# The first expert of six lanes fixed by its number and its load moved ahead of the routing, with LayerNorm sums of added chunks

**Trace summary.** One profiled execution on the slowest core, in us unless ns is written; L12 is line 12 of the kernel. 1 busy time (PEld: TensorE's weight loads), 2 busy tenths in 40 slices (PEclk: granted clock), 3 DMA queues, 4 the chain that ended last, 5 costly groups with the idle time before them and its releaser, 6 DMA issues.

```text
span 1633.2 us, 21822 instructions
## 1 busy us (share of the span) xinstructions
PE 1493.8 (91%) x8416; PEld 1191.2 (73%) x8416; DVE 718.0 (44%) x975; ACT 363.8 (22%) x458; POOL 286.9 (18%) x175
## 2 busy tenths in 40 slices
PE   4799999999999999988999999999838899799967
PEld 2559999999999999977999999778623333233312
DVE  4631024777433488857332333567731111111128
ACT  3652121222111111121422321333301011011103
POOL 2001212322222223210232232100010010001031
PEclk9799999999999999999999999999859999899978
DMA  9572101121110121200112112533269699997646
GB/s 399 228 264 76 52 27 52 51 77 53 52 51 26 56 73 51 77 26 26 52 51 77 52 51 79 167 106 106 88 246 410 269 417 428 426 382 324 270 191 262
DMA packets 45160, 252.03 MB, mean 154 GB/s; under 512 B 7243, under 2 KB 7243, under 8 KB 30640
## 3 DMA queue, kind: packets, MB, share of 16 engines
q1 hardware_dynamic: 34832, 220.10, 35.9%
q0 software_dynamic: 6400, 17.23, 2.7%
q10 hardware_dynamic: 3888, 14.16, 2.1%
HBM read 284.38 MB, written 36.63 MB: 197 GB/s over the span
## 4 chain that ended last, share of the span: by engine, by line
PE 76%; DVE 6%; DMA 6%; issue 4%; ACT 3%; POOL 2%; SPq 2%; DVEq 0%; ACTq 0%; POOLq 0%
PE ps L687 47%; PE ps L890 10%; PE ps L904 5%; PE ps L768 5%; DMA we<-w_exp 3%; PE ps L673 3%; POOL w_lo L1215 2%; DMA h_f_area<-w_mod 1%; PE ps L874 1%; PE ps L937 1%; ACT S L1034 1%; PE ps L632 1%; ACT w_hi L979 1%; PE ps L740 1%; PE ps L791 1%
## 5 line engine op out<-in xcount | busy, mean ns | idle before, releaser
L1215 POOL TENSOR_TENSOR w_lo<-raw,w_hi 128x1024 fp32r<-128x1024 f32 x92 | 223.1, 2425 | 759.1 <-ACT w_hi L979 688.2
L687 PE MATMUL ps<-h_hi,w_hi 128*128 128x344 f32 x1440 | 307.7, 322 | 14.5 <-POOL w_lo L1215 7.9
L687 PE MATMUL ps<-h_lo,w_hi 128*128 128x344 f32 x1440 | 305.7, 320 | 0.0
L687 PE MATMUL ps<-h_hi,w_lo 128*128 128x344 f32 x1440 | 304.0, 319 | 0.0
L687 PEld LDWEIGHTS ps<-h_hi,w_hi 128*128 128x128 f32 x1440 | 240.9, 188 | 21.3 <-issue 19.9
L687 PEld LDWEIGHTS ps<-h_lo,w_hi 128*128 128x128 f32 x1440 | 243.6, 189 | 0.0
L687 PEld LDWEIGHTS ps<-h_hi,w_lo 128*128 128x128 f32 x1440 | 239.9, 188 | 0.0
L890 PE MATMUL ps<-we,xgT 128*64 128x512 f32 x864 | 199.6, 616 | 23.1 <-issue 23.1
L1391 DVE SCALAR_TENSOR_TENSOR G<-G,sm 128x1024 f32<-128x1024 f32 x120 | 183.8, 1532 | 19.7 <-DVE G L1391 17.7
L890 PEld LDWEIGHTS ps<-we,xgT 128*64 128x64 f32 x864 | 63.2, 141 | 140.7 <-issue 140.7
L979 ACT ACTIVATE w_hi<-raw 128x1024 fp32r<-128x1024 f32 x92 | 97.0, 1056 | 208.5 <-PE ps L687 208.3
(11 more groups left out here) (274 smaller groups left out, 1562.9 us busy)
## 6 DMA issues: line engine op xcount, KB each, us to landing
we<-w_exp SPq DMA_DIRECT2D x54, 2048.0 KB, 14.6
we<-w_exp SPq DMA_DIRECT2D x54, 1024.0 KB, 22.5
raw<-w_gate SPq DMA_DIRECT2D x32, 768.0 KB, 4.8
raw<-w_mix SPq DMA_DIRECT2D x14, 1024.0 KB, 4.8
y_scratch<-yb ACTq DMA_DIRECT2D x27, 512.0 KB, 9.4
h_f_area<-w_mod SPq DMA_DIRECT2D x8, 1024.0 KB, 22.8
m<-w_mod SPq DMA_DIRECT2D x8, 1024.0 KB, 8.9
G<-w_mod SPq DMA_DIRECT2D x8, 1024.0 KB, 6.0
```

Source lines behind the costliest of these rows:

```text
L687: mmi = pe.matmul(ps[:, 3 * s + a, 0:TT], w[:, s, k, :], rr[:, k, a, :], start=(k == 0 and x == 0), stop=(k == nk - 1 and x == 2))
L1215: pool.tensor_tensor(w_lo[:, s, :, :].rearrange("p k n -> p (k n)"), raw[:, s, :], w_hi[:, s, :, :].rearrange("p k n -> p (k n)").bitcast( ...
```

**Old kernel.**

| what | before |
|---|---|
| time of the profiled execution | 1634.93 us |
| its span | 1633.2 us |
| PE, DVE, ACT, POOL busy | 91%, 44%, 22%, 18% of the span |
| granted TensorE clock, mean | 0.96 |
| moved by DMA | 252.03 MB, 154 GB/s over the span |
| LayerNorm sums on PE (L740), first and second | 6.95 and 7.22 us |
| end of the last projection tile, first gathered rows landed | 1168.2 us, 1219.0 us |
| last step's down matmuls end | 1570.8 us |

**Computes.**

```python
yd = jax.nn.silu(_layernorm(dc, d_ln_g, d_ln_b))      # mean and variance over 512 channels
m = sum over 4 branches of sigmoid(gate) * (y_branch @ w_branch)
x = x + g1 * (m @ w_out)
h = rmsnorm(x) * (1 + sc2) + sh2
# 4 groups of 8 experts: the top group, then the top 2 experts in it; 2 x 1032 choices over 32 experts
ys = (silu(xb @ w_eg[e]) * (xb @ w_eu[e])) @ w_ed[e]  # w_eg, w_eu 1024 x 256, w_ed 256 x 1024
y = rmsnorm(x + g2 * (weighted sum of each token's two ys))
```

**Change tried.** Lane p starts with expert p (p = 0 to 5), whatever the counts: its weights need no routing result, so they are loaded from a fixed address. Lane 0's are issued when the last projection matmul is done, those of lanes 1 to 4 after the last tile's normalised rows have been sent to be stored, and lane 5's when the first gather has landed. For that the areas on chip are reordered (G and m before y, so that lanes 0 to 4 lie over areas that are free by then), and `rt` and `in_block` move to other areas. After its own expert's blocks each lane goes on in the row of the other experts' blocks; an expert of the first six without tokens still takes one block. MAX_TURNS goes from 11 to 17, so the table has 102 columns in place of 66, and the loops over turns, whose bodies are skipped past the last turn, have six more rounds; the zeroed scratch grows. The matmul that spreads the expert numbers now comes after the table's. LayerNorm's sums: VectorE adds the four chunks, and one set of ones-matmuls takes the sum.

```diff
-MAX_TURNS = 11
+MAX_TURNS = 17
+BIG = 1024.0
...
-                        sp.dma_start(yd[bass.ds((i + (2 * 3 * MIN_TURNS + gpair)) * HB, HB), :].rearrange("r (a n) -> (r a) n", a=2),
-                                     zeros[:, :]).then_inc(y_zero, 16)
+                        sp.dma_start(yd[bass.ds((i + (3 * MIN_TURNS + gpair)) * P, P), :].rearrange("r (a n) -> r a n", a=2),
+                                     zeros[:, :].unsqueeze(1).to_broadcast([P, 2, 512])).then_inc(y_zero, 16)
...
+            def load_first(place):
+
+                sp.dma_start(we[:, place, 0:GUW], A["w_exp"][place, :, 0:GUW]).then_inc(we_in[place], 16)
+                sp.dma_start(we[:, place, GUW:], A["w_exp"][place, :, GUW:]).then_inc(wd_in[place], 16)
+
             for p in range(TILES):
                 at, n = pos_rows(p)
+                if p == TILES - 1:
+                    sp.wait_ge(o_prod, TILES)
+                    load_first(0)
                 sp.wait_ge(x1_done, p + 1)
...
-            sp.wait_ge(blocks_done, 1)
-            sp.wait_ge(rank_tile, TILES)
...
+            for place in range(1, PLACES - 1):
+                load_first(place)
...
-            ex = [expert(place) for place in range(2)]
-            for place in range(2):
-                load_gate_up(ex[place], place)
-            for place in range(2):
-                load_down(ex[place], place)
-            ex = [expert(place) for place in range(2, PLACES)]
+            for q in range(2):
+                sp.wait_ge(x1_out[q], 16 * (5 - q))
+                sp.wait_ge(h2_out[q], 16 * (5 - q))
+            sp.wait_ge(h2_turned, TILES)
             sp.wait_ge(xg_in[0], 16)
-            load_gate_up(ex[0], 2)
-            sp.wait_ge(xg_in[1], 16)
+            load_first(PLACES - 1)
             sp.wait_ge(blocks_done, 2)
...
@@ ln_sums (PE)
-                for ch in range(KW):
-                    if which == 1:
-                        pe.wait_ge(ln_sq, ch + 1)
-                    elif ch == 0:
-                        pe.wait_ge(ln_in, 1)
-                    for a in range(NT):
-                        rhs = dc[:, ch, a * TT:(a + 1) * TT] if which == 0 else ln_row(ch + 1)[:, a * TT:(a + 1) * TT]
-                        mmi = pe.matmul(ps[:, 3 + a, 0:TT], ones, rhs, start=(ch == 0), stop=(ch == KW - 1))
-                    mmi.then_inc(ln_prod, 1)
+                pe.wait_ge(ln_in, 1 + which)
+                for a in range(NT):
+                    mmi = pe.matmul(ps[:, 3 + a, 0:TT], ones, (ln_row(1) if which else sbf(2))[:, a * TT:(a + 1) * TT],
+                                    start=True, stop=True)
+                mmi.then_inc(ln_prod, 1)
...
@@ DVE, before the first sums
-            dve.engine_nop().then_inc(ln_in, 1)
+            link(tt(sbf(2), dc[:, 0, :], dc[:, 1, :], ADD))
+            link(tt(sbf(2), sbf(2), dc[:, 2, :], ADD))
+            tt(sbf(2), sbf(2), dc[:, 3, :], ADD).then_inc(ln_in, 1)
...
@@ DVE, before the second sums
+                if ch == 1:
+                    for j in range(1, KW):
+                        dve.wait_ge(ln_sq, j + 1)
+                        added = tt(ln_row(1), ln_row(1), ln_row(j + 1), ADD)
...
@@ DVE, the table: before the one-hot comparison
+            begin = nb[:, 0:PLACES]
+            link(ts(begin, begin, 1.0, None, ALU.max))
             link(dve.tensor_tensor_scan(end, ones[:, 0:NE], nb, 0.0, MUL, ADD))
...
+            link(dve.tensor_reduce(rt[:, 31:32], many[:, 0:NE], AXX, ADD))
+            link(dve.tensor_reduce(turns_, rt[:, 31:32 + PLACES], AXX, ALU.max))
...
-            dve.wait_ge(expert_prod, 1)
-            cp(block_e[:, 0:BLOCKS], ps[:, 5, 0:BLOCKS]).then_inc(blocks_done, 1)
...
+            link(tt(over, first.unsqueeze(2).to_broadcast(by_edge), starts.unsqueeze(1).to_broadcast(by_edge), ALU.is_le))
+            link(tt(over, over, begin[:, 1:].unsqueeze(1).to_broadcast(by_edge), MUL))
+            link(dve.tensor_reduce(skip, over, AXX, ADD))
+            link(tt(first, first, skip, SUB))
+            link(ts(skip, first, BIG, -BIG, ALU.is_ge, MUL))
+            link(tt(first, first, skip, ADD))
...
-            stt(slots[:, :], where, float(HB), rest_, MUL, ADD).then_inc(blocks_done, 1)
+            link(stt(slots[:, :], where, float(HB), rest_, MUL, ADD))
+            dve.wait_ge(expert_prod, 1)
+            cp(block_e[:, 0:BLOCKS], ps[:, 5, 0:BLOCKS]).then_inc(blocks_done, 2)
```

More of the change, by code:

```diff
@@ L182, in build @@
             [("below_wo_f32", [P, KD, D], F32), ("wo_f32", [P, KD, D], F32)])
-        y_hi, y_lo, xt, h2, turn, MK, rt, ri, r3, in_place_end = area(
+        G, m_hi = area("area_G", KW * GLW + KW * T, [("G", [P, KW * GLW + KW * T], F32)], [("m_hi", [P, KD, T], F32R)])
+        m, m_lo = area("area_m", KD * T, [("m", [P, KD * T], F32)], [("m_lo", [P, KD, T], F32R)])
+        y_hi, y_lo, xt, h2, turn, MK, ri, r3, in_place_end = area(
             "area_y", 2 * KW * T, [("y_hi", [P, KW * T], F32R), ("y_lo", [P, KW * T], F32R)],
             [("xt", [P, 2, D], F32), ("h2", [P, 2, D], F32), ("turn", [P, 2 * D], F32),
-             ("MK", [P, 3, TILES * NE], F32), ("rt", [P, 152], F32), ("ri", [P, 16], U32), ("r3", [P, R3W], F32),
+             ("MK", [P, 3, TILES * NE], F32), ("ri", [P, 16], U32), ("r3", [P, R3W], F32),
              ("in_place_end", [P, 2, P], F32R)])
@@ L190, in build @@
             "area_raw", 2 * KD * P, [("raw", [P, 2, KD * P], F32)], [("in_place_most", [P, 2 * TILES - 2, P], F32R)])
-        _, mod_const, w_hi, w_lo, rows, before = area(
+        _, mod_const, w_hi, w_lo, rows, before, rt = area(
             "area_w", 4 * KD * P, [("below_mod_const", [P, 2 * KD * P], F32), ("mod_rows_const", [P, 4, 512], F32)],
[L194 to L199, removed]
+            [("w_hi", [P, 2, KD, P], F32R), ("w_lo", [P, 2, KD, P], F32R)], [("rows", [P, 3, D], F32), ("before", [P, TILES + 1, NE], F32), ("rt", [P, 152], F32)])
+        S, in_block = area("area_S", 3 * SW, [("S", [P, 3 * SW], F32)], [("in_block", [P, 2 * TILES, BLOCKS], F32R)])
         zeros = tensor("zeros", [P, 512])
-        m, m_lo = area("area_m", KD * T, [("m", [P, KD * T], F32)], [("m_lo", [P, KD, T], F32R)])
         ps = ctx.enter_context(nc.psum_tensor("ps", [P, 8, 512], F32))
@@ L215, in build @@
         sixes, thr, many = spare[:, 0:NE], spare[:, 32:32 + MAX_Q], spare[:, 72:72 + 2 * NE]
-        turn_of, place_of, later, turns_, half, code, span = (spare[:, 50 + j:51 + j] for j in range(7))
+        turn_of, place_of, later, turns_, half, code, span, held = (spare[:, 50 + j:51 + j] for j in range(8))
         pair_e, edges = spare[:, 58:60], spare[:, 60:60 + PLACES - 1]
+        spare2 = sm[:, COLS["cdw"][0]:COLS["cdw"][1]]
+        upto, own, starts = spare2[:, 0:2 * PLACES], spare2[:, 12:14], spare2[:, 14:14 + PLACES - 1]
+        upto_held = spare2[:, 20:20 + 2 * PLACES]
         h2T = turn[:, 0:D].rearrange("p (k n) -> p k n", k=KD)
@@ L396, in build @@
         h2d = nc.dram_tensor("h2_scratch", (T, D), F32).ap()
-        yd = nc.dram_tensor("y_scratch", (3 * MIN_TURNS * P + 4 * KD * HB, D), F32).ap()
+        yd = nc.dram_tensor("y_scratch", (STEPS * P, D), F32).ap()
         def tile_rows(t):
@@ L517, in _ @@
                     sp.dma_start(O["tail_d"], gl[:, :, LP:LP + CD - 1 + NS]).then_inc(stored, 16)
+            sp.dma_start(yd[(STEPS - 1) * P:STEPS * P, :].rearrange("r (a n) -> r a n", a=2),
+                         zeros[:, :].unsqueeze(1).to_broadcast([P, 2, 512])).then_inc(y_zero, 16)
             sp.wait_ge(tails, 1)
@@ L849, in _ @@
                       ).then_inc(rank_tile, 3)
-            pe.wait_ge(expert_in, 1)
-            pe.matmul(ps[:, 5, 0:BLOCKS], code.to_broadcast([P, P]), ident[:, 0:BLOCKS], start=True, stop=True
-                      ).then_inc(expert_prod, 1)
             pe.wait_ge(hot_done, 1)
@@ L860, in _ @@
             mmi.then_inc(table_prod, 1)
+            pe.wait_ge(expert_in, 1)
+            pe.matmul(ps[:, 5, 0:BLOCKS], code.to_broadcast([P, P]), ident[:, 0:BLOCKS], start=True, stop=True
+                      ).then_inc(expert_prod, 1)
             pe.wait_ge(table_done, 2)
@@ L1145, in _ @@
             act.wait_ge(blocks_done, 2)
-            act.wait_ge(y_zero, 16 * 4 * KD)
+            act.wait_ge(y_zero, 16 * (4 * KD + 1))
             last = act.value_load(block_e[0:1, BLOCKS:BLOCKS + 1], min_val=MIN_TURNS - 1, max_val=MAX_TURNS - 1)
@@ L1486, in _ @@
             dve.wait_ge(stored, 16 * 5)
-            dve.engine_nop().then_inc(ln_in, 1)
+            link(tt(sbf(2), dc[:, 0, :], dc[:, 1, :], ADD))
+            link(tt(sbf(2), sbf(2), dc[:, 2, :], ADD))
+            tt(sbf(2), sbf(2), dc[:, 3, :], ADD).then_inc(ln_in, 1)
             dve.memset(sbf(0, 0, PC), 0.0).then_inc(gap_zero, 1)
-            dve.wait_ge(ln_prod, KW)
+            dve.wait_ge(ln_prod, 1)
             ts(three(ln_row(0)), pset(1), 1.0 / W, None, MUL).then_inc(evac[1], 1)
@@ L1516, in _ @@
```

(50 more changed lines are left out.)

**Predicted.** PE was taken to set the pace in the C stage and, at 11.69 us a step, in the expert part. Terms -9.5 - 18 - 5 + 3.7 = -29 us gave 1606 us, between 1596 and 1619.

**Outcome.** Run time went down by 0.6%.

The kernel after takes 1625.72 us (median of 4 runs, 1624.27 to 1628.1) beside 1635.55 us for the kernel before on the same chip (4 runs): ratio 0.994, 95% interval 0.9929 to 0.9952. It is faster by about 10 us, a gain of 0.6% that is clear of the noise, and it lies outside the forecast range of 1596 to 1619 us.

The account below looks back on a forecast made before the run.

Parts of the forecast that it names:

- Load of four of the six experts in the idle stretch, shorter gather, no stall before the fourth step: Expert part: first gather about 3 us, first step 3 us sooner, 13 us stall before fourth step gone; -18 us.
- Half of the stall in turn 5 gone: Expert part, turn 5: half the stall of about 10 us and 2.6 of clock goes with the new cut; -5 us.
- LayerNorm: C stage: both sets of ones-matmuls fall to a quarter, about 10.5 us less; PE may wait 1 us; net -9.5 us.
- Table chain +4 us: Before the first gather: 102 columns for 66 and more VectorE links lengthen the table chain by some 4 us.
- Six more skipped rounds: Before the last step's VectorE copy: six more skipped loop rounds cost +3.7 us.
- A tenth turn, 1641 us: Expert part: an empty block of a first-six expert overflows the 54, 35 us more; slower overall given 0.04.

**Why the prediction was right in direction and wrong in size.**

The main cause: the change wins nearly what it was forecast to win up to the fourth step (26.6 of 27.5 us), and then cutting the lanes at the experts 0 to 5 bunches the loads, for which the forecast had no term. With these inputs each of the six has a single block of rows, so all six lanes change expert at turn 1 and five at turn 2: 11 loads of 3 MB in two turns, where the old cut has 6. The DMA queues run full at 413 to 427 GB/s from 1222 to 1292 us, PE waits 10.3 us for weights before the seventh step, and the lower clock behind that wait costs 3.0 more (32 gate-up matmuls in 10.06 us in place of 7.02). With the old cut of the lanes and the same early loads that wait is gone, and the kernel takes 1614.28 us in place of 1625.72, which would have been inside the forecast range: the cut costs about 11 us. With the new cut and late loads it takes 1655.49 us. Both cuts load 34 experts; only the turns in which they come differ.

The difference of the two profiles, 10.9 us by their spans, adds up like this. The waits are worked out from the starts of the steps at 11.69 us a step, and the clock's share from the length of the 32 gate-up matmuls behind a wait, 7.02 us at full clock.

| term | forecast | measured |
|---|---|---|
| LayerNorm, up to the end of the projection | -9.5 | -4.9 |
| early loads, up to the fourth step and its clock | -18 | -21.7 |
| new wait before the seventh step, with its clock | none | +13.3 |
| wait in turn 5, with its clock | -5 | -3.2 |
| skipped rounds, with the clock behind them | +3.7 | +5.0 |
| the very end | none | +0.6 |
| sum | -28.8 | -10.9 |

Point by point, with what the forecast said:

- **Load of four of the six experts in the idle stretch, shorter gather, no stall before the fourth step: -18 us.** Right, and a little too small. From the end of the projection to the fourth step the kernel gains 25.0 - 4.9 = 20.1 us, and that step's gate-up matmuls take 7.02 us in place of 8.64. The queues go from 20 to 428 GB/s in the stretch ahead of the table. From the start of GpSimd's instruction to the landing of the rows the first gather takes 4.5 us in place of 11.7 (the 9.41 us that the forecast went by begin 2.3 us behind that start).
- **Half of the stall in turn 5 gone, since the lanes are cut elsewhere: -5 us.** This step failed, and it is the main miss, less by its own size than by what it left out. The stall did shrink: the wait from 9.6 to 7.6 us, the clock's share from 2.6 to 1.4, which is -3.2. But the new cut was taken as a chance with only an upside, and it brought the new stall of 10.3 + 3.0 = 13.3 us before the seventh step. Which experts come first, and how many blocks each has, was to be had from the reference ahead of the run. The number of loads is the same in all, but a lane has one buffer and can't fetch its next expert before it has used the one in it, so a turn with six changes (19 MB, 44 us at 427 GB/s by estimate) doesn't fit into its 35 us of PE, however early the first six were.
- **LayerNorm: -9.5 us.** The mechanism was right, the size wrong. Alone it is worth 4.6 us (1630.29 beside 1634.9 us). The matmuls shrink as forecast (1.99 us in place of 6.95 at full clock), but PE waits 2.8 us for VectorE's three adds, not 1: a last merge of 1.8 us and four last taps of the convolution, 1.3 us each, are still in front of them. In the kernel with LayerNorm alone the clock fell after that idle time, and the first sum took 1.5 us more than in the kernel after. Up to the next stage 6.5 us were gained in the kernel after, but only 4.9 by the end of the projection: there the wait for the first turned tile was followed by 4 us at a granted clock of 0.68, and the 12 matmuls that take 2.86 us in the kernel before took 4.37. All five kernels with the new sums show 4.2 to 4.4 us there; why the clock falls at that place only with them was not tested.
- **Table chain +4 us (inside the -18).** Too high. The 18 matmuls with 102 columns take 4.09 us where those with 66 take 4.07; from the last tile's logits matmuls (from 1174.67 us) to the start of the gather's instruction the chain is 29.4 us beside 27.8 before, +1.7.
- **Six more skipped rounds: +3.7 us.** Right in kind and near in size, but part of a larger cost. The rounds cost 3.2 us (0.54 each), and the gap that they open lets the clock fall: the last 16 matmuls run at 0.54 to 0.61 and take 5.37 us in place of 3.67 (6.02 and 6.21 us in the two other kernels with eight skipped rounds). With two skipped rounds it is 3.67 again, and the whole is 1622.27 us in place of 1625.72.
- **A tenth turn, 1641 us.** Did not come: experts 0 to 5 all have tokens, and the 51 blocks fit into 9 turns.

On the clock, both gaps show a fall: behind 5 us nearly idle at the end, and behind the 2.8 us before the first sum in three of the five kernels that have it (six matmuls in 2.52, 3.38 and 3.48 us, beside 1.99 in the two others). The Trainium skill ("TensorE: Matmul & The Clock Gate", Part 1: The HAM clock gate) says that the hardware sets the clock by how busy PE has been, and both gaps agree with it. It also says there that the point of transition varies from run to run; with one trace of each kernel the runs here can't tell that from a difference between the kernels.

What stays open: how much of the LayerNorm term the clock takes back on average, since each kernel has one trace; and 0.6 us at the very end (final gathers and sums) are not accounted for.

**What to carry to other kernels.**

When a schedule is rearranged so that the first loads are known early, count the loads of every later stage as well: with one buffer per lane the mean number of loads can fit while two stages in a row, here with six and five changes, do not. Six lanes that all start with an expert of one block are such a case. And before work is taken from TensorE by putting adds in front of it, look at what the engine that adds has still queued; a gap of 3 us costs itself and can cost the clock behind it, as it did in three of five traces here.

**What was not expected of the hardware.**

- The 18 matmuls that build the table take 4.07 us with 66 columns and 4.09 us with 102, at a granted clock of 0.50 in both: here the width cost nothing.
- With one core at work its DMA moved 427 GB/s over 35 us, most of it weights from HBM, and 428 GB/s in the 10 us ahead of the table. The Trainium skill ("DMA: Bandwidth & Descriptors", Where 436 GB/s comes from) gives about 358 GB/s as a core's limit for transfers from HBM and 435 for the fabric, and notes a measurement of 425 near the second; the runs here are near the second too, above the first, and the measurement decides.
- A skipped round of a loop with a condition in it costs VectorE's queue 0.54 us; two rounds with what stands round them are 1.43 us, eight are 4.65 us, from the end of the last full step on PE to the start of VectorE's copy for the last 16 matmuls.
